# Attention scores of pairs 1 to 3 as three fp32r passes over halves, and three weight buffers in place of four

### Which function is being tuned?

```python
def stick_breaking_attention(q, k, v):
    scale = Dh ** -0.5
    for i in range(S // Q_BLOCK):                       # blocks of 128 queries
        z = jnp.einsum('bqhd,bkhd->bhqk', qb, kb).astype(jnp.float32) * scale
        mask = s_idx[None, :] < t_idx[:, None]
        log_beta = jax.nn.log_sigmoid(z)
        log_1m_beta = jnp.where(mask, jax.nn.log_sigmoid(-z), 0.0)
        cum = jnp.cumsum(log_1m_beta, axis=-1)
        log_a = log_beta + cum[..., -1:] - cum
        a = jnp.where(mask, jnp.exp(log_a), 0.0)
        outs.append(jnp.einsum('bhqk,bkhd->bqhd', a.astype(v.dtype), vb))
```

### Which lines change?

For pairs 1 to 3 (units 4 to 15), queries and keys are also stored as an fp32r high half (ScalarE copy) and a low half (GpSimd subtraction), and the scores are three fp32r products of these halves, each with one head in the upper and one in the lower 64 rows, issued in turn. Pair 0 keeps its float32 product, and so do the scores of the two halo tokens. The halves of the keys of pairs 1 and 3 take the place of the fourth weight buffer, so the weight blocks of this stage turn through three. The raw keys have two places in use in place of three, and some copies, subtractions and small loads move to other places in their engine's order. The load of the second output block waits for the last scores.

```diff
+STAGE_SLOTS = 3
+RAW_SLOT = (0, 1, 1, 0)
...
     if b in STAGE1:
-        return STAGE1.index(b) % EARLY
+        return STAGE1.index(b) % STAGE_SLOTS
...
+        pair_keys = {1: at("keys_13", 88, [2, S], F32R), 2: at("keys_2", 195, [2, S], F32R)}
+        pair_keys[3] = pair_keys[1]
+        pair_queries = {1: (at("queries_1_hi", 190.875, [2, BAND], F32R)[:, :, :], at("queries_1_lo", 188.8125, [2, BAND], F32R)[:, :, :]),
+                        2: (at("queries_hi", 147, [2, BAND], F32R)[:, :, :], at("queries_lo", 149, [2, BAND], F32R)[:, :, :]),
+                        3: tuple(xh[:, n, 0:2 * BAND].rearrange("p (h t) -> p h t", h=2) for n in range(2))}
...
             weights(B_OUT1)
             weights(B_OUT1 + 4)
-            weights(B_OUT1 + 1)
             weights(B_OUT1 + 2)
             weights(B_OUT1 + 3)
+            sy.wait_ge(sig("z_ready"), UNITS)
+            weights(B_OUT1 + 1)
...
+            def keys_lo(p):
+
+                pool.wait_ge(sig("pair_hi"), 2 * p - 1)
+                pool.tensor_tensor(pair_keys[p][:, 1, :], kraw[RAW_SLOT[p]][:, :], pair_keys[p].bitcast(F32)[:, 0, :],
+                                   ALU.subtract).then_inc(sig("pair_lo"), 1)
+
+            def queries_lo(p):
+
+                hi, lo = pair_queries[p]
+                pool.wait_ge(sig("pair_hi"), 2 * p)
+                pool.tensor_tensor(lo[:, 0, :], qraw[p % 3][:, CONV_HALO:], hi.bitcast(F32)[:, 0, :], ALU.subtract)\
+                    .then_inc(sig("pair_lo"), 1)
...
+            def keys_hi(p):
+
+                emptied(sc, f"k{p}0")
+                emptied(sc, f"k{p}1")
+                if p == 2:
+                    block_used(sc, B_MEM + 3)
+                sc.activation(pair_keys[p][:, 0, :], kraw[RAW_SLOT[p]][:, :], ACT.Copy).then_inc(sig("pair_hi"), 1)
+
+            def queries_hi(p):
+
+                emptied(sc, f"q{p}")
+                if p == 3:
+                    ready(sc, "k31")
+                sc.activation(pair_queries[p][0][:, 0, :], qraw[p % 3][:, CONV_HALO:], ACT.Copy).then_inc(sig("pair_hi"), 1)
...
-                if (u, at) == (5, 1):
+                if (u, at) == (5, 2):
+                    keys_hi(2)
+                if (u, at) == (6, 0):
+                    queries_hi(2)
                     copy_hi(B_K[3])
...
-                if (u, at) == (9, 2):
+                if (u, at) == (10, 0):
                     copy_hi(B_PV[0])
...
                     gate_act(1)
-                    copy_hi(B_MG[0])
                 if (u, at) == (11, 0):
                     halo_hi()
+                    copy_hi(B_MG[0])
...
-                if u % 4 == 0:
-                    for use in (f"k{p}0", f"k{p}1", f"q{p}"):
+                if u and u % 4 == 0:
+                    pe.wait_ge(sig("pair_lo"), 2 * p)
+                if u == 0:
+                    for use in ("k00", "k01", "q0"):
                         emptied(pe, use)
-                if u == 0:
                     pe.wait_ge(*marked("late_ready"))
                     emptied(pe, "v5")
                 wait(pe, "product", 2 * u)
 
-                for h in range(2):
-                    own = rows_of(h)
-                    ins = pe.matmul(ps[:, Z_BANK + h, c0:], qraw[p % 3][own, own_queries(u)],
-                                    kraw[p % 3][own, first:first + HALF - c0], start=True, stop=half == 1,
-                                    skip_group_check=True)
+                at_keys = slice(first, first + HALF - c0)
+                queries = slice(own_queries(u).start - CONV_HALO, own_queries(u).stop - CONV_HALO)
+                for n, (a, b) in enumerate(((0, 0), (0, 1), (1, 0)) if p else ((0, 0),)):
+                    for h in range(2):
+                        own, z = rows_of(h), ps[:, Z_BANK + h, c0:]
+                        if p == 0:
+                            ins = pe.matmul(z, qraw[0][own, own_queries(u)], kraw[0][own, at_keys], start=True, stop=half == 1,
+                                            skip_group_check=True)
+                            continue
+
+                        ins = pe.matmul(z, pair_queries[p][a][own, 0, queries], pair_keys[p][own, b, at_keys], start=(n == 0),
+                                        stop=(n == 2 and half == 1), skip_group_check=True)
```

More of the change, by code:

```diff
@@ L248, in build @@
         h_y, h_sel = at("h_y", 186.5, [PAIRS, 2], F32), at("h_sel", 186.5625, [16], F32)
-        h_low, h_all = at("h_low", 147, [2 * PAIRS, 64], F32), at("h_all", 149, [2 * PAIRS, 64], F32)
+        h_low, h_all = at("h_low", 139, [2 * PAIRS, 64], F32), at("h_all", 141, [2 * PAIRS, 64], F32)
         ybuf = at("ybuf", 186.75, [KC, W], F32)
@@ L286, in build @@
         qsq, qrot = at("qsq", E0 + 7, [KC, 64], F32), at("qrot", E0 + 13, [KC, 16], F32)
-        rope_rows, gains = at("rope_rows", 195, [2, OWN], F32), at("gains", 196, [64], F32)
+        rope_rows, gains = at("rope_rows", 205, [2, OWN], F32), at("gains", 206, [64], F32)
         h2, h3 = (xh[:, :, 0:BAND], xh[:, :, BAND:2 * BAND]), (xl[:, :, 0:OWN], xl[:, :, OWN:2 * OWN])
@@ L292, in build @@
         ktab = cst[:, C_ZERO:C_ZERO + P]
-        turns, qgain = cst[:, C_PERM:C_PERM + 6 * ROT].rearrange("p (b w) -> p b w", b=3), at("qgain", 197, [64], F32)
+        turns, qgain = cst[:, C_PERM:C_PERM + 6 * ROT].rearrange("p (b w) -> p b w", b=3), at("qgain", 206.25, [64], F32)
         qnorm, rown = at("qnorm", D0 + 9.5, [3 * KC], F32), at("rown", D0 + 9.75, [2, 2], F32)
@@ L471, in _ @@
                 weights(b)
-            block_used(sy, B_MEM + 3)
-            sy.dma_start(rope_rows[0:ROT, :, :], rope[0:ROT, :, 0:OWN]).then_inc(sig("rope_in"), 16)
             for b in STAGE1[10:17]:
                 weights(b)
+            ready(sy, "mtok")
+            sy.dma_start(rope_rows[0:ROT, :, :], rope[0:ROT, :, 0:OWN]).then_inc(sig("rope_in"), 16)
             sy.wait_ge(sig("pw_zero"), 1)
@@ L486, in _ @@
             sy.wait_ge(sig("const_in"), 16)
-            sy.dma_start(ktab[:, 0:2 * ROT], ropeq).then_inc(sig("ktab_in"), 16)
-            sy.dma_start(qgain[:, :], gainq).then_inc(sig("gain_in"), 16)
+            sy.dma_start(ktab[:, 0:2 * ROT], ropeq).then_inc(sig("turns_in"), 16)
+            sy.dma_start(qgain[:, :], gainq).then_inc(sig("turns_in"), 16)
             weights(B_OUT1)
             weights(B_OUT1 + 4)
-            weights(B_OUT1 + 1)
             weights(B_OUT1 + 2)
             weights(B_OUT1 + 3)
+            sy.wait_ge(sig("z_ready"), UNITS)
+            weights(B_OUT1 + 1)
             for b in range(B_OUT1 + 5, SPLIT):
@@ L589, in _ @@
                 pool.memset(hq[n][:, :], 0.0).then_inc(sig("hq_zero"), 1)
-            pool.memset(vback[0][0:1, 0, :], 0.0).then_inc(sig("v_first"), 1)
+            pool.memset(vback[0][0:1, 0, :], 0.0).then_inc(sig("hq_zero"), 1)
             weight_lo(B_K[0])
@@ L601, in _ @@
                         memory_square(k)
+                if u == 1:
+                    keys_lo(1)
+                    queries_lo(1)
                 if u == 2:
                     weight_lo(B_K[2])
+                if u == 3:
                     weight_lo(B_Q[2])
-                if u == 3:
                     weight_lo(B_MQ[0])
-                if u == 4:
+                if u == 5:
                     weight_lo(B_MQ[1])
-                if u == 5:
+                    keys_lo(2)
                     weight_lo(B_K[3])
                 if u == 6:
+                    queries_lo(2)
                     weight_lo(B_Q[3])
                     weight_lo(B_SG[0])
-                if u == 7:
+                if u == 8:
+                    keys_lo(3)
                     weight_lo(B_SG[1])
                 if u == 9:
+                    queries_lo(3)
                     block_used(pool, B_K[3])
@@ L619, in _ @@
                     weight_lo(B_SG[2])
+                if u == 10:
                     weight_lo(B_PV[0])
-                if u == 10:
                     gate(0)
@@ L713, in halo_low @@
             def halo_low():
+                sc.wait_ge(sig("pair_lo"), 2 * PAIRS - 3)
                 for n, use in enumerate(("ha", "hb")):
@@ L894, in beside @@
                     memory_split(7)
-                if (u, at) == (2, 0):
+                if (u, at) == (1, 1):
+                    keys_hi(1)
+                if (u, at) == (1, 2):
+                    queries_hi(1)
+                if (u, at) == (2, 1):
                     copy_hi(B_K[2])
-                if (u, at) == (2, 2):
-                    copy_hi(B_Q[2])
                 if (u, at) == (3, 0):
                     memory_key_square()
+                    copy_hi(B_Q[2])
                 if (u, at) == (3, 1):
@@ L905, in beside @@
                     copy_hi(B_MQ[0])
-                if (u, at) == (4, 1):
+                if (u, at) == (5, 0):
                     copy_hi(B_MQ[1])
-                if (u, at) == (5, 1):
+                if (u, at) == (5, 2):
+                    keys_hi(2)
+                if (u, at) == (6, 0):
```

(27 more changed lines are left out.)

### What did one profiled run look like?

How to read it: one execution, slowest core, us unless ns; L and a number is a source line. 1 busy time by engine, 2 the same in 40 slices (tenths; PEclk the granted TensorE clock), 3 DMA queues, 4 the chain that set the end, 5 groups by cost and what they waited for, 6 DMA issues and landing times.

```text
span 450.3 us, 7284 instructions; the slowest of 8 cores (448.2 to 450.3 us)
## 1 busy us (share of the span) xinstructions
PE 441.6 (98%) x2790; PEld 382.2 (85%) x2790; DVE 263.2 (58%) x447; ACT 252.2 (56%) x441; POOL 248.3 (55%) x140
## 2 busy tenths in 40 slices
PE   8899999999999999999999999999999999999997
PEld 7688887877788878877898999999999999876765
DVE  2797454336456466656646354497663345985572
ACT  3782673634424545779525566425444477877970
POOL 0005023303223404657935487986998868999874
PEclk9899999999999999999999999999999999999999
DMA  7980445133014032311842766656565668799611
GB/s 164 279 269 3 142 156 172 47 117 119 1 47 119 23 89 62 92 49 48 201 148 78 197 180 188 188 186 186 188 186 177 187 177 271 189 282 273 190 47 47
DMA packets 33481, 64.87 MB, mean 144 GB/s; under 512 B 3084, under 2 KB 22188, under 8 KB 33448
## 3 DMA queue, kind: packets, MB, share of 16 engines
q1 hardware_dynamic: 32904, 64.16, 49.1%
q10 hardware_dynamic: 544, 0.26, 0.2%
HBM read 61.79 MB, written 0.52 MB: 138 GB/s over the span
## 4 chain that ended last, share of the span: by engine, by line
PE 86%; POOL 5%; DVE 2%; ACT 2%; DMA 2%; issue 1%; SPq 0%; DVEq 0%
PE ps L1867 16%; PE ps L1868 15%; PE ps L1869 15%; PE ps L2251 9%; POOL weights_a L585 3%; PE ps L1895 3%; PE ps L2110 3%; PE ps L2084 3%; PE ps L1925 3%; PE ps L1911 3%; DMA xin<-in_x 2%; PE ps L2363 2%; PE ps L2444 2%; PE ps L2365 2%; PE ps L2364 2%; POOL weights_c L585 1%
## 5 line engine op out<-in xcount | busy, mean ns | idle before, releaser
L513 POOL TENSOR_TENSOR weights_a<-weights_in_a,weights_a 128x1024 fp32r<-128x1024 f32 x46 | 109.7, 2404 | 109.9 <-ACT weights_a L662 109.6
L1868 PE MATMUL ps<-xl,weights_a 128*128 128x258 f32 (+3 forms) x376 | 111.5, 297 | 0.0
L1868 PEld LDWEIGHTS ps<-xl,weights_a 128*128 128x128 f32 x376 | 71.1, 189 | 1.5
L1867 PE MATMUL ps<-xh,weights_a 128*128 128x258 f32 (+3 forms) x216 | 68.5, 317 | 0.0
L1869 PE MATMUL ps<-xh,weights_a 128*128 128x258 f32 (+3 forms) x216 | 66.3, 307 | 0.0
L662 ACT ACTIVATE weights_a<-weights_in_a 128x1024 fp32r<-128x1024 f32 x46 | 48.1, 1055 | 22.7 <-DMA weights_in_a<-in_w 22.7
L1226 DVE TENSOR_TENSOR split_a<-ps,split_a 128x512 fp32r<-128x512 f32 (+1 forms) x32 | 20.9, 654 | 55.2 <-ACT split_a L684 55.2
L1867 PE MATMUL ps<-xl,weights_a 128*128 128x258 f32 (+1 forms) x176 | 49.8, 283 | 0.0
L1869 PE MATMUL ps<-xl,weights_a 128*128 128x258 f32 (+1 forms) x176 | 49.5, 281 | 0.0
L1867 PEld LDWEIGHTS ps<-xh,weights_a 128*128 128x128 f32 x216 | 40.7, 188 | 7.1 <-issue 5.6
L1869 PEld LDWEIGHTS ps<-xh,weights_a 128*128 128x128 f32 x216 | 40.7, 188 | 2.1
(11 more groups left out here) (332 smaller groups left out, 1089.2 us busy)
## 6 DMA issues: line engine op xcount, KB each, us to landing
weights_in_a<-in_w SPq DMA_DIRECT2D x68, 512.0 KB, 3.8
weights_in_b<-in_w SPq DMA_DIRECT2D x22, 512.0 KB, 4.4
weights_in_c<-in_w SPq DMA_DIRECT2D x8, 512.0 KB, 6.7
xin<-in_x SPq DMA_DIRECT2D x5, 512.0 KB, 14.4
vback<-vtok SPq DMA_DIRECT2D x4, 448.0 KB, 3.5
xin<-in_x SPq DMA_DIRECT2D x3, 384.0 KB, 10.8
weights_in_a<-in_w SPq DMA_DIRECT2D x3, 384.0 KB, 11.9
xs<-in_x SPq DMA_DIRECT2D x1, 1032.0 KB, 12.0
```

Of the source, the lines that this page charges most:

```text
L513: pool.tensor_tensor(wlo[s][:, :, :], wraw[s][:, :, :], whf[s][:, :, :], ALU.subtract).then_inc(sig(f"w_lo{s}"), 1)
L1867: pe.matmul(dst, whi[s][:, k, :], a, start=(n == 0), stop=False)
L1868: pe.matmul(dst, whi[s][:, k, :], z, start=False, stop=False)
```

### How fast was the old version?

| | |
|---|---|
| median of 3 runs | 452.75 us (452.23 to 473.55) |
| the profiled execution | 452.09 us, span of its slowest core 450.3 us |
| spans of the 8 cores | 448.2 to 450.3 us |
| granted TensorE clock | 0.996 to 1.0 of full speed |
| PE busy | 441.6 us (98%) |
| PEld busy | 382.2 us (85%) |
| DVE, ACT, POOL busy | 263.2, 252.2, 248.3 us (58%, 56%, 55%) |
| chain that ended last | PE 86%, POOL 5%, DVE 2%, ACT 2%, DMA 2% |
| DMA | 64.87 MB, mean 144 GB/s |

### Faster or slower?

The edit cost 1.3% of the run time.

The kernel became slower. The median of six runs is 459.49 us, beside 452.62 us for the kernel before on the same chips; the ratio is 1.0134, with a 95% interval of 1.0099 to 1.017. The profiled execution took 459.61 us. Medians in this document are over all executions of a kernel, ratios over those without a disturbed die (here 458.45 us beside 452.38 in the mean), so kernels are compared by their ratios.

The account below looks back on a forecast made before the run. TensorE was taken to bound the attention stage: 3.0 us less for scores and 1.0 less for the gap behind them, against 0.5 us for ScalarE held up before copies, gave 449.2 us, range 446.0 to 454.0.

Parts of the forecast that it names:

- the term for the buffers: Attention stage with three buffers: ScalarE may stand before a copy whose block has not landed, delaying sigmoids; 0.5 us in all.
- The forecast for the fp32r scores: Scores of 12 units: three fp32r products, two heads side by side, save 0.25 us a unit, 3.0 us.
- a gap behind the scores that would go: First fp32r product after float32 scores comes after 0.43 us against 0.23; this goes in some units, saving 1.0 us.
- the 0.80 that I assumed: A unit's scores on TensorE: three fp32r products, heads side by side, about 0.70 us, with some 0.1 for the start.
- The sum's 4.0 us: Attention stage: 3.0 us less from cheaper scores and 1.0 us less from the gap behind them.
- The rival that was named: Scores: fp32r products in 64 rows do not overlap, 1.38 us a unit, 0.32 more in 12 units, 456.6 us; no separate chance.
- off the path: Attention stage: added GpSimd subtractions (three of 2.4 us, three small) and six ScalarE copies cost nothing, as both engines idle much.

### Why was the prediction wrong?

The prediction was 449.2 us, faster than the kernel before, with 446.0 to 454.0 as its range and 0.94 for a change within 2%. The time was 459.49 us, 1.3% above the kernel before: within 2%, but outside the range and the other way.

**The main cause** is a weight block of the output projection that comes late. With three weight buffers in the attention stage, the first and third output blocks must wait for buffers that the two pool gates use until the end of the stage. The change also put the load of the second block behind those of the third and the fourth in the one load queue, although its own buffer was free from about 222 us on. So the three loads go out together from 234.78 us on, and the second block, the last of them, lands at 244.83 us, when TensorE has waited 3.2 us for it (slowest core; 0.6 to 3.2 us in the eight). When only that load was moved ahead in the queue, the wait and the lowered clock were gone in every core, and the ratio to the kernel before fell from 1.0134 to 1.0030 (medians 459.49 and 454.49 us), which is about three quarters of the loss. When the old kernel, with four buffers and float32 scores, issued the second, third and fourth blocks' loads as late, it took 455.06 us, a ratio of 1.0061: the same wait and the same lowered clock, though smaller in all, as the stage in front did not grow there.

**The step that failed** is the term for the buffers, "which I put at 0.5 us in all". It looked at one condition, that ScalarE might stand before a copy within the stage. What happens to the loads that follow the stage was left out, both the other buffers and the moved load. Before, the first and the second output block went out at 217.69 and 225.12 us. After the change the first and the third take the buffers that come free last (231.48 and 234.78 us), and the second goes out behind the third. In place of 0.5 us stand:
- the wait at the second output product, by which its start fell back 1.9 us in the mean of the cores and 3.3 in the slowest;
- the clock behind it. The 56 products that follow took 12.1 us in three cores and 13.7 to 15.1 us in the other five. Their granted clock averaged 0.66 in the worst stretch, which means 1.2 GHz for part of it;
- 2.05 us in the mean in the attention stage itself, measured with three buffers, float32 scores and no halves (167.85 us against 165.80; 1.6 us without one core whose clock fell within the stage). ScalarE stood before weight copies for 18.5 us of the stage in the slowest core after the change, where it had been 1.3 us before, and what stands behind such a copy in its order comes late too. This is the condition that the term did name, sized at a quarter of what it cost.

The Trainium skill, Perfetto Trace Analysis, section Tensor Engine Instruction, says that ScalarE, VectorE and GpSimd run strictly in order of issue. The trace agrees: when, in the kernel with the early load, the memory probabilities were moved ahead of one weight copy, ScalarE stood 2.66 us at the next copy, the split of the attention weights ran right behind it, and the kernel gained nothing (453.57 us, ratio 1.0039 beside 1.0030).

**The gain was mis-sized.** The forecast for the fp32r scores (fp32r is the faster float32 format: 0.23 us for 512 columns, where plain float32 took 0.88) took 0.25 us off in each of 12 units, 3.0 us, and 1.0 us more for a gap behind the scores that would go. The mechanism was right: the two heads' fp32r products run side by side, since six records of 512 columns take 0.89 to 0.91 us, where one by one they would take 1.38 (six times 0.23). But the group took 0.90 us, not the 0.80 that I assumed, in place of 1.06, and the first product behind it still took 0.43 us. With the passes alone in the old kernel the stage was 1.61 us shorter, and the time 451.68 us (ratio 0.9986, 0.9970 to 1.0003). The sum's 4.0 us were 1.6.

**The rival that was named** (the fp32r products of the two heads do not overlap, 456.6 us) is not what happened, although the time came out on its side: they do overlap, and the scores became cheaper.

**The halves.** The additional copies and subtractions were said to be off the path. That was not quite so. From 165.80 us, less 1.61 for the passes, plus 2.05 for the buffers, comes 166.24; the stage took 166.73. The 0.5 us that are left (0.9 without the core whose clock fell) fall to the halves and to what the parts do to each other; which of the two was not separated. The waits point at the halves: after the change TensorE waited 0.6 us for a weight block's low half from GpSimd and 0.7 and 0.4 us at two results of VectorE, and with three buffers and no halves 0.2, 0.5 and 0.2 us (core 5 of each).

**Why it shows so much in the metric.** The stage took the same time in all cores before, within 0.1 us. After the change ScalarE waits there for loads that land sooner in one core than in another, and the stage spreads over 2 us (165.69 to 167.80); so do the wait behind it (0.6 to 3.2 us) and the 56 products (12.1 to 15.1 us). The slowest core is paid: 457.6 us, where the fastest core of the same execution took 448.6. Each core's extra time came out of the same places, so the mean loss of 3.5 us (448.95 to 452.40) became 7.3 in the slowest.

What stays open: what exactly decides whether the clock falls behind a wait, how the last 0.5 us of the stage are shared, and what three buffers would cost with these loads in their old order. The stage was read from one profiled execution of each kernel.

### What carries over to other kernels?

When a ring of buffers is made smaller, follow it beyond the stage: list for each load that comes after it which buffer it takes now, when that buffer comes free, and what stands behind it in the same queue. Issue a load whose buffer is free ahead of one that must wait. A load that lands just in time is a matter of chance on eight cores, the slowest one sets the time, and an idle TensorE can pay a second time through its clock. A saving of 0.15 us in each of 12 places, under 2 us in all, is gone with a single wait of 1.4 us, if the clock falls behind it: that took another 1.7 us here.

### What did the runs show of the hardware that was not expected?

The clock is a second part of the bill, and it does not go by the length of the wait alone. In the three kernels with the late block (the one after, the one with three buffers and float32 scores, and the old one with the late loads), 23 cores waited at the second output product, 0.6 to 3.2 us. In 11 of them the 56 products behind took 13.7 to 15.1 us in place of 12.1; the others ran on at full clock. It held at the seven shortest waits (0.6 to 1.36 us) and fell at the four longest (2.5 to 3.2 us); between them it fell in seven cores and held in five, and it fell at 1.4 us in one core and held at 2.3 us in another of the same execution. In four of the 11 it fell before the wait was over, as in the slowest core, 0.8 us before. Of the 33 cores, of all seven kernels, that did not wait there, none slowed in this place.

The Trainium skill, TensorE: Matmul & The Clock Gate, section What's actually happening, says that a gate sets the array's clock by how busy TensorE has lately been, and adds that where the change falls varies from run to run, since the hardware's watch does not start with the kernel. That agrees with a fall that came in this place only with idle time and yet not with all of it; that the phase is what decides was not tested here.

Inside a group the second pair of products, two heads in 64 rows each, started 0.34 us after the first, and the third 0.23 us after the second, the price of one full fp32r product; but the group has a fixed part. The six products of 512 columns took 0.90 us, where three steps of 0.23 us would be 0.69, and those of 384 columns took 0.72 us; by the difference the fixed part is an estimated 0.2 us a group.
